# One copy of z for both token halves, issued from two queues, and the last gate pair kept in SBUF

## The reference, cut to the part around the change

The layer is a macaron block: SwiGLU, a mixer of two gated branches, a projection, SwiGLU again, a gated embedding. The change lies in the mixer: in branch B's depthwise convolution (width 31), and in how sigmoid(gate_B) comes to branch B's projection.

## Time and profile before

| what | value |
|---|---|
| time, median of three runs | 3077.26 us (3070.98 to 3291.48) |
| the profiled execution | 3071.55 us, span 3070.0 us (core 2) |
| PE / DVE / ACT busy share of the span | 92% / 61% / 19% |
| chain that ended last: PE, DMA, SyncE's queue | 77%, 9%, 5% |
| of which line 2398 (SyncE issuing the copies of z) | 5% |
| PE busy, granted clock, DMA share in 1240 to 1290 us (gl pairs with convolution) | 31.87 of 50 us, 0.80, 0.46 |
| the same in 1740 to 1840 us (ga pairs) | 99.53 of 100 us, 1.00, 0.84 |
| the same in 1840 to 1900 us (end of gate B, start of pb) | 50.80 of 60 us, 0.91, 0.97 |

### The profile page before, as it was taken

The page is one execution under the profiler, slowest core; times in us unless marked ns, Lnnn a source line. Parts: engine busy times, 40 slices in busy tenths (PEclk is TensorE's granted clock), DMA queues, the critical chain, the costliest instruction groups (busy, mean ns, idle before and its releaser), DMA issues.

```text
span 3070.0 us, 48368 instructions; the slowest of 8 cores (3044.0 to 3070.0 us)
## 1 busy us (share of the span) xinstructions
PE 2838.9 (92%) x16159; PEld 1342.3 (44%) x16345; DVE 1887.9 (61%) x2949; ACT 587.4 (19%) x967; POOL 380.1 (12%) x453
## 2 busy tenths in 40 slices
PE   6999999999999897667788998999999999999997
PEld 2554555555444443223333443444444444444445
DVE  3476567666563684334458887716776667566467
ACT  3111111111121301111123331021111111111233
POOL 0001100110140000111100001431001000100430
PEclk9999999999999998888899999999999999999999
DMA  9489944795674444444465789955559855975633
GB/s 199 73 166 147 157 86 85 121 157 107 150 178 87 83 83 100 108 98 103 113 153 142 196 205 250 237 178 131 99 90 140 145 83 91 155 144 103 155 75 110
DMA packets 118192, 405.50 MB, mean 132 GB/s; under 512 B 16192, under 2 KB 40896, under 8 KB 86592
## 3 DMA queue, kind: packets, MB, share of 16 engines
q0 software_dynamic: 40880, 257.71, 49.7%
q1 hardware_dynamic: 67856, 132.11, 13.7%
q10 hardware_dynamic: 9216, 12.59, 1.1%
HBM read 520.70 MB, written 96.47 MB: 201 GB/s over the span
## 4 chain that ended last, share of the span: by engine, by line
PE 77%; DMA 9%; SPq 5%; DVE 5%; issue 3%; ACT 1%; POOL 0%; DVEq 0%; POOLq 0%; ACTq 0%
PE ps L649 30%; PE ps L856 14%; PE ps L579 12%; PE ps L704 11%; SPq L2398 5%; PE ps L770 4%; PE ps L929 4%; DMA low<-low 3%; PE ps L883 2%; DMA ring<-f1u 1%; DMA gbsp<-low 1%; DMA low<-xT 1%; DMA low<-masp 1%; DMA h<-masp 1%; DMA hsp<-h 1%
## 5 line engine op out<-in xcount | busy, mean ns | idle before, releaser
L649 PE MATMUL ps<-low,ring 128*128 128x512 bf16 x1881 | 415.9, 379 | 3.2 <-DVE h L1417 1.1
L649 PE MATMUL ps<-h,ring 128*128 128x496 bf16 x1824 | 389.1, 373 | 0.0
L856 PE MATMUL ps<-h,ring 128*128 128x512 bf16 x1318 | 308.7, 387 | 13.0 <-ACT tmp L1263 8.4
L856 PE MATMUL ps<-low,ring 128*128 128x512 bf16 x1298 | 304.0, 382 | 16.1 <-DVE tmp L2075 9.8
L649 PEld LDWEIGHTS ps<-low,ring 128*128 128x128 bf16 x1920 | 187.8, 98 | 227.9 <-issue 1.7
L649 PEld LDWEIGHTS ps<-h,ring 128*128 128x128 bf16 x1824 | 177.4, 98 | 199.6 <-issue 1.6
L579 PE MATMUL ps<-h,ring 128*128 128x496 bf16 (+2 forms) x1016 | 203.2, 355 | 12.0 <-DMA ring<-f1g 9.2
L856 PEld LDWEIGHTS ps<-h,ring 128*128 128x128 bf16 x1344 | 132.8, 100 | 180.2 <-issue 30.9
L856 PEld LDWEIGHTS ps<-low,ring 128*128 128x128 bf16 x1344 | 129.5, 98 | 175.2 <-issue 27.7
L883 PE MATMUL ps<-low 128*32 128x512 bf16 x1024 | 74.1, 440 | 125.8 <-DVE low L1895 104.7
L1666 DVE SCALAR_TENSOR_TENSOR tmp<-ps,tmp 128x496 f32<-128x496 f32 (+1 forms) x128 | 84.2, 678 | 116.8 <-PE ps L704 115.3
(11 more groups left out here) (259 smaller groups left out, 3690.1 us busy)
## 6 DMA issues: line engine op xcount, KB each, us to landing
ring<-win POOLq DMA_DIRECT2D x48, 1024.0 KB, 13.3
ring<-f1g POOLq DMA_DIRECT2D x22, 1024.0 KB, 14.4
ring<-f1u POOLq DMA_DIRECT2D x22, 1024.0 KB, 10.8
ring<-f2g POOLq DMA_DIRECT2D x22, 1024.0 KB, 14.9
ring<-f2u POOLq DMA_DIRECT2D x22, 1024.0 KB, 10.6
low<-low SPq DMA_DIRECT2D x256, 67.5 KB, 2.5
ring<-f1d POOLq DMA_DIRECT2D x16, 1024.0 KB, 11.4
hsp<-h POOLq DMA_DIRECT2D x32, 512.0 KB, 16.7
```

Of the source, the lines that this page charges most:

```text
L649: ins = e.matmul(ps[:, b, lo:], w[:, k, :], xo[:, k, lo:], start=(k == 0 and m in (4, 3, 1, 6)), stop=(k == 7), skip_group_check=True)
L856: ins = e.matmul(ps[:, b, :], w[:, k, :], xo[:, k, :], start=(k == 0 and m in (4, 3, 1, 6)), stop=(k == 7), skip_group_check=True)
```

```diff
--- before.py
+++ after.py
@@ -169,12 +169,13 @@
 
 V_GROUPS = [(x, cb, tb) for cbs in ((0, 1), (2, 3)) for x in (A, B) for cb in cbs for tb in range(4)]
 MIX = ([("u", n) for n in range(4)] + [("gl", n) for n in range(8)] + [("gb", n) for n in range(2)]
-       + [("ga", n) for n in range(8)] + [("gb", n) for n in range(2, 4)] + [("pb", n) for n in range(4)])
+       + [("ga", n) for n in range(8)] + [("gb", n) for n in range(2, 4)] + [("pb", n) for n in (3, 0, 1, 2)])
+PB = tuple(n for s, n in MIX if s == "pb")
 MIX_AT = {key: i for i, key in enumerate(MIX)}
 CONV_IN = {("gl", n + 1) if n < 7 else ("gb", 0): n for n in range(8)}
 CONV_BEHIND = {2: 0, 5: 1, 1: 2, 6: 3}
 CQ = 8
-CZ = 4 * (CQ - 1) + TN
+CZ = 4 * (CQ - 1) + T
 MIX_STAGES = ("u", "gl", "ga", "gb", "pb")
 OUTS = (21, 12, 22, 11)
 HALF_OF = {21: A, 12: B, 22: B, 11: A}
@@ -346,15 +347,15 @@
     xnh_f = xnh[:, :, :].rearrange("p k n -> p (k n)").bitcast(F32)
     ma_at = [G[:, 12288 + i * 1024:13312 + i * 1024].bitcast(F32) for i in range(4)]
     z4_at = 4 * (HN + T)
-    z4 = [G[:, z4_at + i * 4 * CZ:z4_at + (i + 1) * 4 * CZ].rearrange("p (j n) -> p j n", n=CZ) for i in range(4)]
-    dg_at = z4_at + 16 * CZ
+    z4 = [G[:, z4_at + i * 4 * CZ:z4_at + (i + 1) * 4 * CZ].rearrange("p (j n) -> p j n", n=CZ) for i in range(2)]
+    dg_at = z4_at + 8 * CZ
     dg = [G[:, dg_at + i * 1024:dg_at + (i + 1) * 1024].rearrange("p (j q n) -> p j q n", j=4, n=CR) for i in range(4)]
     y_at = [hh_f, cc4[:, 2, :], cc4[:, 3, :]]
     g_tail = G[:, 16384:17408].bitcast(F32)
     wmT_f = wmT[:, :, :].rearrange("p g i -> p (g i)").bitcast(F32)
     dww_f = dww[:, :, :, :].rearrange("p i c k -> p (i c k)")
     yl_at = [cc4[:, 0, :], cc4[:, 1, :], hh_f, g_tail, xnh_f]
-    gs_at = [tmd[:, :], xnh_f, dww_f, wmT_f, cc4[:, 0, :], cc4[:, 1, :], hh_f, g_tail]
+    gs_at = [tmd[:, :], xnh_f, dww_f, wmT_f, hh_f, g_tail]
     yb_at = [sq[:, 2, :], sq[:, 3, :]] + [f.bitcast(BF16)[:, a:a + TN] for f in (wmT_f, dww_f) for a in (0, TN)]
     pb_block = [hb[:, i * 4096:(i + 1) * 4096].bitcast(F32) for i in (2, 3, 6)] + [low[:, 21504:25600].bitcast(F32)]
     pb_at = [tuple(pb_block[i // 2][:, (i % 2 * 2 + a) * TN:(i % 2 * 2 + a + 1) * TN] for a in range(2)) for i in range(8)]
@@ -430,10 +431,10 @@
     ya_ok = sem("ya_ok")
     ma_ok = sem("ma_ok")
     ma_st = [sem("ma_st%d" % i) for i in range(4)]
-    z4_ld = [sem("z4_ld%d" % i) for i in range(4)]
+    z4_ld = [sem("z4_ld%d" % i) for i in range(2)]
     y_st = [sem("y_st%d" % i) for i in range(3)]
     y_ld = [sem("y_ld%d" % i) for i in range(5)]
-    g_st = [sem("g_st%d" % i) for i in range(8)]
+    g_st = [sem("g_st%d" % i) for i in range(6)]
     yb_st = [sem("yb_st%d" % i) for i in range(6)]
     yb_ld = {m: sem("yb_ld%d" % m) for m in (2, 7, 5, 6)}
     pb_ld = [sem("pb_ld%d" % i) for i in range(8)]
@@ -455,12 +456,23 @@
     pg_ok = sem("pg_ok")
     o_ok = sem("o_ok")
 
+    def z_part(n, half, i, s4):
+
+        r = (2 * half + i) * CR
+        return z[r:r + CR, 2 * n % 4:2 * n % 4 + 2, 1 + s4:1 + s4 + CZ]
+
+    def z4_part(half, i, s4):
+        return z4[half][s4 * CR:(s4 + 1) * CR, 2 * i:2 * i + 2, :]
+
     def gs_slot(n, i):
-        return (8 * n + i) % (4 if n < 2 else 8)
+        return i % 4 if n == 0 else (8 * (n - 1) + i) % 6
 
     def gs_count(n, i):
 
-        return sum(gs_slot(*k) == gs_slot(n, i) for k in itertools.product(range(4), range(8)) if k <= (n, i))
+        return sum(gs_slot(*k) == gs_slot(n, i) for k in itertools.product(range(3), range(8)) if k <= (n, i))
+
+    def gs_total(slot, stages):
+        return sum(gs_slot(n, i) == slot for n in range(stages) for i in range(8))
 
     def yb_count(slot, items):
         return sum(q % 6 == slot for q in range(items))
@@ -846,9 +858,9 @@
                         e.wait_ge(ws_ok, at(ws_ok, (s, n, g, m)))
                     name = operand(s, g)
                     if m not in (2, 5):
-                        if (s, n, g) in (("u", 0, 0), ("ga", 0, 1), ("pb", 0, 0)):
+                        if (s, n, g) in (("u", 0, 0), ("ga", 0, 1), ("pb", PB[0], 0)):
                             e.wait_ge(xs_ok, at(xs_ok, (name, m)))
-                    elif (s, n, g) == ("pb", 0, 0):
+                    elif (s, n, g) == ("pb", PB[0], 0):
                         e.wait_ge(yb_ld[m], 16)
                     w = weights_of((s, n, g), m, t)
                     xo = xops[name][m]
@@ -877,10 +889,10 @@
             i = c % 4
             bank_at(b, ("conv", k))
             e.wait_ge(dg_ok, at(dg_ok, c))
-            e.wait_ge(z4_ld[k % 4], 128 * (k // 4 + 1))
+            e.wait_ge(z4_ld[c % 2], 128 * (k // 4 + 1))
             for q in range(CQ):
                 for j in range(4):
-                    ins = e.matmul(ps[j * CR:(j + 1) * CR, b, :], dg[i][:, j, q, :], z4[k % 4][:, j, 4 * q:4 * q + TN],
+                    ins = e.matmul(ps[j * CR:(j + 1) * CR, b, :], dg[i][:, j, q, :], z4[c % 2][:, j, x * TN + 4 * q:x * TN + 4 * q + TN],
                                    start=(q == 0), stop=(q == CQ - 1), skip_group_check=True,
                                    tile_position=(0, j * CR))
             ins.then_inc(mm_ok, ev(mm_ok, ("conv", k)))
@@ -910,11 +922,11 @@
         def made(x, k):
 
             if k == 0:
-                e.wait_ge(m_ok, at(m_ok, (2, 7)))
+                e.wait_ge(m_ok, at(m_ok, (PB[2], 7)))
             elif k % 2 == 0 and x == A:
-                e.wait_ge(md_ok, at(md_ok, (3, 6 + k % 4 // 2)))
+                e.wait_ge(md_ok, at(md_ok, (PB[3], 6 + k % 4 // 2)))
             else:
-                e.wait_ge(m_ok, at(m_ok, (3, (0 if x == A else 4 if k % 2 else 2) + k % 4 // 2)))
+                e.wait_ge(m_ok, at(m_ok, (PB[3], (0 if x == A else 4 if k % 2 else 2) + k % 4 // 2)))
 
         def wo():
             for x, q in wo_units():
@@ -924,7 +936,7 @@
                     use = ("wo", x, dc)
                     b = bank(use)
                     for k in range(NDC):
-                        if dc == 0 and k in (0, 12, 13, 14, 15):
+                        if dc == 0 and k in (0,) + tuple(range(4 * PB[3], 4 * PB[3] + 4)):
                             made(x, k)
                         ins = e.matmul(ps[:, b, :], wt[:, k, l * 128:(l + 1) * 128], mm[:, x, k, :], start=(k == 0),
                                        stop=(k == NDC - 1), skip_group_check=True)
@@ -1188,9 +1200,15 @@
             g, w = i % 2, OUTS[i // 2]
             c, x = mix_chunk("gb", n, g, w), HALF_OF[w]
             use = ("gb", n, i)
-            slot, count = gs_slot(n, i), gs_count(n, i)
-            if count > 1:
-                e.wait_ge(g_st[slot], 16 * (count - 1))
+            if n < 3:
+                slot, count = gs_slot(n, i), gs_count(n, i)
+                if count > 1:
+                    e.wait_ge(g_st[slot], 16 * (count - 1))
+                if n == 1 and slot == 4:
+                    e.wait_ge(y_st[0], 176)
+                    e.wait_ge(ysum_ok, at(ysum_ok, 30))
+                if n == 1 and slot == 5:
+                    e.wait_ge(mm_ok, at(mm_ok, ("conv", 31)))
             if n == 2 and slot == 0:
                 e.wait_ge(ma_ok, at(ma_ok, ("ga", 7, 21)))
             if n == 2 and slot in (2, 3):
@@ -1209,6 +1227,11 @@
             if w == 11:
                 e.wait_ge(st_ok, at(st_ok, ("gb", n, 11, g)))
                 src, frees = tP[g], [("tmp", ("gb", n, "P", g))]
+            if n == 3:
+                if w == 11:
+                    e.wait_ge(mm_ok, at(mm_ok, ("gb", 3, 7, 1)))
+                e.activation(pb_at[i][0], src, AF.Sigmoid).then_inc(sg_ok, ev(sg_ok, use, frees))
+                return
             e.activation(gs_at[slot], src, AF.Sigmoid).then_inc(sg_ok, ev(sg_ok, use, frees))
             e.wait_ge(sg_ok, at(sg_ok, use))
             e.dma_start(out=gbsp[:, x, c, :], in_=gs_at[slot]).then_inc(
@@ -1221,12 +1244,21 @@
             if q >= 6:
                 e.wait_ge(yb_st[slot], 16 * (q // 6))
             elif slot >= 2:
-                e.wait_ge(g_st[3 if slot < 4 else 2], 64)
+                k = 3 if slot < 4 else 2
+                e.wait_ge(g_st[k], 16 * gs_total(k, 2))
             e.wait_ge(yn_ok, at(yn_ok, q))
             e.activation(yb_at[slot], yl_at[q % 5], AF.Silu, bias=vecs[:, V_CB, c:c + 1],
                          scale=vecs[:, V_CG, c:c + 1]).then_inc(yb_ok, ev(yb_ok, q))
             e.wait_ge(yb_ok, at(yb_ok, q))
             e.dma_start(out=ybsp[:, x, c, :], in_=yb_at[slot]).then_inc(yb_st[slot], 16)
+
+        def z_copies(n, half):
+
+            e.wait_ge(z_ok, at(z_ok, ("gl", n, 11)))
+            if n:
+                e.wait_ge(mm_ok, at(mm_ok, ("conv", 4 * n - 3 + 2 * half)))
+            for s4 in range(4):
+                e.dma_start(out=z4_part(half, 1, s4), in_=z_part(n, half, 1, s4)).then_inc(z4_ld[half], 16)
 
         def conv_out(k):
@@ -1252,6 +1284,9 @@
 
         def pair(s, n):
             after = following_pair(s, n)
+            unit = CONV_IN.get((s, n))
```

(74 more changed lines are left out.)

## The result

The changed kernel takes 2930.57 us against 3075.59 us before (medians): a ratio of 0.953, 95% interval 0.951 to 0.955, or 145 us. Some executions of either kernel ran slow, with the cores of one die at a lower granted clock; the ratios, and the times and ranges of the experiments, leave these out, so that some experiments rest on one execution. The profiled execution has a span of 2928.8 us on core 0, its slowest (before: 3070.0 us on core 2).

A forecast was written before the change was run, and what follows sets the result against it. The prediction took TensorE to be bound by the copies of z in the convolution. Savings of 108 us waiting, 28 us clock and 6 us gate stage made 142, from about 3073 to 2931 us, between 2898 and 2972.

The forecast's parts named there:

- SyncE's issuing bounds the stage: Convolution stage: TensorE is bound by the copies of z that SyncE issues one after the other, waiting 125.8 us.
- the sum: Whole kernel: savings of 108 + 28 + 6 = 142 us, taken from about 3073 us, giving 2931 us.
- the waits: Convolution: of 15.7 us of TensorE waiting a unit, 1 to 3 stay; 8 x 13.5 = 108 us saved.
- the clock: Convolution: matmuls at half clock around a wait return to full speed, about 3.5 us a unit, 28 in all.
- The last copy lands 14 to 18 us after z is ready: Convolution unit: last landing at 14 to 18 us, with ScalarE's second four about 10 us in, last issue near 12.
- The copies then go ahead of the weight tiles: Convolution unit: the copies precede the weight tiles that the last ones met before, at 10.31 us for one landing.
- Half of the copies on a second queue brings SyncE's part of the row to about 6 us: Convolution unit: 16 copies, eight on each of two queues, cut SyncE's part from about 22 us to about 6.
- Half clock behind a wait: Convolution: the block after a wait ran 3.60 us against 1.84, and work on both sides slowed; about 3.5 us a unit.
- The gate part wins about 6 us: Gate stage: the last gate pair no longer waits for stores; about 6 of TensorE's 8.4 us loss go.
- what six buffers give back: Gate stage: six buffers instead of eight for pair two, with sooner need of the last sums, may lose 2 us.
- The strongest way to the other side: Convolution: 16 larger copies drain no faster, ScalarE's issues delay bank copies; unit 50 us, about 3045 us; within 2%, chance 0.04.

## Why the prediction was right, and where it missed

**The result.** The changed kernel took 2930.6 us against 3075.6 (medians); 2931 had been forecast, within 2898 to 2972.

**The main cause.** Before, SyncE issued 32 copies of z for each of the eight units one after the other, 22 us in a row. The ones at its end were issued after two 1 MB weight tiles and landed in 10 to 14 us instead of 2. VectorE's halo product waited for the last of them, and this product frees the PSUM bank of the unit's second convolution block, so TensorE stood still and then ran a stretch at half clock: 122.7 us of waiting in the convolution stage, of which 0.7 was left. Halving the number of issues in a row ended that. Four combinations show it, by the length of the convolution stage (mean of the cores):

| pieces a unit | all from SyncE | from SyncE and ScalarE |
|---|---|---|
| 32 | 401.0 us | 268.7 us |
| 16 | 249.5 us | 250.4 us |

These four all have the changed buffers and gate part, and move nearly the same bytes; the kernel before, whose copies overlap by a few columns, has 389.8. (In the 401.0 the first block has to wait for sixteen pieces where it needed eight before. Its trace has TensorE waiting 2.2 to 3.7 us at the first block of every unit, where the kernel before waited at the second alone; in the mean of the cores the stage has 5.6 us more of waiting and 5.6 us more of matmul time.) Either halving of the row takes most of the loss away, 16 copies all of it, and both together win no more than 16 copies on one queue. Putting 32 pieces back on SyncE brought the time back to 3089 us, where the kernel before took 3077 to 3087.

**"SyncE's issuing bounds the stage": right.** The convolution stage fell from 389.8 to 250.4 us, 139.4 us, where the sum had 108 for the waits and 28 for the clock, 136. That the two agree is in part luck, as the parts were off in opposite directions. The waits gave 122.0 us (122.7 to 0.7), 14 more than forecast: 1 to 3 us a unit had been left as waiting, and next to nothing stayed. The clock gave 17.4 us, about 2.2 a unit, where 3.5 a unit had been put. TensorE now runs nearly without a wait through all eight units, 33.6 us each, every block at 1.84 us instead of one at 3.60.

**"The last copy lands 14 to 18 us after z is ready": too late.** It landed 12.1 us after the first issue in the unit read, and 12.0 to 13.3 in the eight units of all cores. The last issue ended 9.6 us after the first instead of near 12, since ScalarE's second four came at 6.6 and not at 10 us. The halo product did not wait for copies at all.

**"The copies then go ahead of the weight tiles": right, and it mattered more than it was given.** The weight tile is issued at nearly the same place, 14.5 us after the first copy in the changed kernel and 14.9 before; but there all copies were out by 9.6 us, and before ten pieces were still to come. With the halo product's wait taken out of the kernel before, TensorE still waited 71.5 us, for pieces that took 11 us behind the tiles, and only 59 us were won. The halo's wait alone is thus not the cause; the length of the row of issues is, by way of both.

**"Half of the copies on a second queue brings SyncE's part of the row to about 6 us": 7.3 us, and without effect on the time.** With all sixteen copies on SyncE the row took 10 to 12 us, the stage 249.5 us and the kernel 2935 us, where the kernel before took 3077 to 3087. The Trainium skill, "DMA: Bandwidth & Descriptors", section "Issuing engines are not separate DMA queues", says that starting DMAs from several engines saves only the sequencer's time to initiate them, as all run on the same 16 DMA engines. The trace agrees: with 32 pieces, where that time was the bound, the second engine saved 132 us of the stage (401.0 to 268.7), and with 16, where it was not, nothing.

**"Half clock behind a wait": right.** The first block behind the wait took 3.60 us before and the next 1.84; only the sum over a unit was put too high, as said above. The Trainium skill, "TensorE: Matmul & The Clock Gate", Part 1, has the two levels as 1.2 and 2.4 GHz; the rows stand at 1.96 to 1. The granted clock from 1240 to 1290 us went from 0.80 to 1.00.

**"The gate part wins about 6 us": wrong.** The stretch from the convolution to the output projection was 398.8 us before and 399.3 after, and the gate part by itself gave a ratio of 0.999 (0.997 to 1.001). The step that failed is the size of what six buffers give back, put at 2 us together with the earlier need of the last sums. The wait for a store did not go but moved into the gate pair before: its last two sigmoids need buffers whose stores were issued only 11 to 14 us earlier and took 13 to 14 and 22 us to land, in a stretch where the DMA engines are busy 90% of the time (1690 to 1730 us after). TensorE's wait behind it was 7.1 us before and 6.2 after (means of the cores). With two more buffers in the changed kernel that wait was gone and the stretch took 390.2 us: 9 us better. So in this stage the direct write can bring more than the forecast 6, and the saving of two buffers took all of it; in the time of the whole kernel, 0.952 against 0.953, the runs do not resolve it.

**The sum came out right partly by chance.** Three sizes were off, the waits by 14 us too low, the clock by 11 too high and the gate part by 6 too high, and they nearly cancel: the mean of the cores fell by 137.6 us against the 142 of the sum. The slowest core of the profiled executions fell by 141.2 us (3070.0 to 2928.8); what is more in the 145 us of the medians lies in the spread of the executions before, 3071 to 3077 us.

**The strongest way to the other side**, copies that drain no faster when they are larger, did not occur: the larger ones landed in 2.5 us at the median with one queue and 3.5 to 4.1 with two, and 16 of them were worth 151 us of the stage against 32 on the same queue. Nor did ScalarE's issues hold back the bank copies so that TensorE waited for them in that stage.

What stays open: how much of the loss before belongs to the weight tiles' place in the queues and how much to the issues alone. The unit read gives an estimate: its last piece was issued 22.4 us after the first and landed at 32.7, and TensorE waited 17.9 us. Had it landed in 2.1 us as the pieces ahead of the tiles did, that wait would be about 8 us shorter; the other 10 or so belong to the row itself. A kernel that holds the tiles back until the copies are out was not tried.

## What to carry to other kernels

When the chain of waits has a row of DMA issues in it, count the issues before the bytes: here one instruction that covers two tiles won more (151 us of the stage) than a second queue that takes half of the row (132), and the second queue helped only as long as the row of issues was the bound. Look at what else enters the DMA engines while the row is still being issued, since pieces behind a large load land late. And when a change takes away a store or a wait but also buffers, follow the reuse distance of those that are left: here the wait only moved one pair earlier, and nothing was won.

## What the runs showed of the hardware

A SyncE issue of a copy takes about 0.6 us, with none to three of 1.0 to 2.9 us in a row of 32, 0.70 us an issue in the mean. A second issuing engine nearly halves such a row when the pieces are small: with 32 pieces of at most 67.5 KB from both, SyncE's issues took 0.59 us and ScalarE's 0.62 in the median, and a unit's last issue ended 12.4 us after its first instead of 21.8 with SyncE alone. With pieces of 131.5 KB from both they slowed each other: 0.90 us a SyncE issue in the mean and 0.87 a ScalarE issue, against 0.64 for the same pieces from SyncE alone, so the sixteen took 9.7 us instead of 11.0. Why is not shown.

SBUF to SBUF copies of 67.5 KB landed in 2.1 us and of 131.5 KB in 2.5 us at the median of a unit from one queue: twice the bytes for 0.4 us more. The same small copies took 10 to 14 us when they were issued behind one or two weight loads of 1 MB.
